# A hybrid decoder step on one Trainium2 core: the last stores, one wait of TensorE and the last sum of squares

## The chip, the cores and the metric

The kernel runs on one core of a Trainium2 chip. The metric is the device time of one execution in microseconds (us); several executions are run and their median is taken. The engines are TensorE (PE, with its weight loads PEld), VectorE (DVE), ScalarE (ACT), GpSimd (POOL) and SyncE (SP); each runs its own list of instructions in order, and they wait for one another through semaphores. DMA transfers are issued by SP or POOL here.

## The reference, cut to what matters

One inference step of a trunk of two layers (gated DeltaNet, then sparse attention), each followed by a causal ConvFFN, for 256 prompt rows and 8 x 8 sample rows, 320 token rows in all, with 1024 features. The change touches the end of it:

```python
def conv_ffn(x, buf, norm_w, w_up, conv_w, w_down):
    h = rms_norm(x, norm_w) @ w_up
    a, gate = jnp.split(h, [D_FF], axis=-1)
    a, new_buf = causal_dwconv(a, buf, conv_w)
    return (jax.nn.silu(a) * gate) @ w_down, new_buf
...
        x = x + y
        y, fb = conv_ffn(x, ffn_conv[i], ffn_norm[i], ffn_w_up[i], ffn_conv_w[i], ffn_w_down[i])
        x = x + y
        fconv_l.append(fb)
    return (rms_norm(x, final_norm), ...
```

with `rms_norm(x, w) = x * rsqrt(mean(x * x) + 1e-6) * w` over the 1024 features. The results are the normalized rows of the prompt and the samples, the last up-projected rows of each sequence (`new_buf`), and the caches of the mixers.

## The kernel before

The activations lie transposed in SBUF: `xT` holds 8 tiles (KD = 8) of 128 features x 320 tokens. Every matrix product is made of three products of rounded halves: low weights x high activations (L621), high x low (L622), high x high (L623). Weights arrive in a ring of four slots, loaded by SP (`stream`, L551, a unit as soon as the unit four before it is multiplied); ScalarE rounds a unit's high half (`high_part`, L582) and VectorE takes the low half (`low_part`, L597). `multiply_unit` is one unit of such products on TensorE.

The second feed-forward (`ffn_stage`, l = 1) multiplies 22 units up (NFT = 22 hidden tiles). For every hidden tile VectorE makes the product of the two branches (L1986), ScalarE its rounded half `hidden_hi` (L1951), VectorE the rest `hidden_lo` (L2002, counted by the semaphore `x_lo`). Beside this TensorE turns the last up-projected rows into PSUM bank 4 (`turn_tail`, L1917), ScalarE copies them to `rows` in six pieces (`copy_rows`, L1955, counted by `rows_copied`, with one count ahead), and POOL stores them (L2036, L2037). Then come the 8 units of the down projection, of 22 x 3 products each. Ahead of them TensorE waits for all the copied rows, `eng.wait_ge(rows_copied, len(ROWS) + 1)`, since the final stage will write bank 4; the products of the last two hidden tiles of the first unit also wait for their own tiles (`from_tile=NFT - 2`).

Behind each down unit j, VectorE adds it to the residual (`add_tile`, L1869), ScalarE writes the tile times the final norm's weight into `hT` (`FinalNorm.act_tile`, L3063) and the tile's squares (`square`, L472), VectorE adds these into one sum per token and partition (`add`, L479, in `rinv`). TensorE turns each weighted tile back to token rows (`pe_turn`, L3012: three transposes) one unit later. At the end (`final_stage`): three small products with a column of ones sum the squares over the partitions (L3018), ScalarE takes the root (L3032, with a table load), VectorE the reciprocal (L3039), TensorE turns the last tile, and ScalarE and VectorE copy three pairs of PSUM banks to `y`, scaled (L3027). POOL waits for each pair and stores it: two stores of 128 rows of 4 KB (L3050) and one of 64 rows (L3052), and then waits until they have landed. Each engine ends with a DRAIN and the events of the program's end (L231).

Of the kernel before, what the change touches and what calls it, by code (L numbers as in the profile page):

```python
# [29 lines left out]
P = 128  # L30
D = 1024
KD = D // P
TP, NB, TQ = 256, 8, 8
TS = NB * TQ
# [10 lines left out]
NFT = FF // P  # L45
# [35 lines left out]
SPLITS = {}  # L81
# [147 lines left out]
def build(nc, ins, outs, where, base_cols):  # L229
    ctx = ExitStack()  # L230
    with ctx:  # L231
        def sem(name):
            return ctx.enter_context(nc.semaphore(name))

        def steps(name, order, loop=False, lag=False):
            return Steps(sem(name), order, loop, lag)
# [7 lines left out]
        psum = ctx.enter_context(nc.psum_tensor("psum", [P, 8, 512], F32))  # L244
# [28 lines left out]
        rinv = space.take(T)  # L273
# [1598 lines left out]
        def ffn_stage(l, norm, next_norm):  # L1872
# [35 lines left out]
            def pe(eng):  # L1908
                def unit(i, j, from_tile=None):
                    multiply_unit(eng, up, i, j, tile, h_high, lambda k: low_rounded[:, k, :], KD, from_tile=from_tile)  # L1910

                def turn_tail(i, j, done):

                    eng.wait_ge(tail_kept, 4 * i + j + 1)
                    if j == 0:
                        eng.wait_ge(rows_copied, i + 1)
                    ins_ = eng.transpose(psum[0:nt, 4, j * P:(j + 1) * P], tails[:, j, 0:nt], ident)  # L1917
                    if done:
                        ins_.then_inc(tails_turned, 1)
                norm.pe_first_unit(eng, tile, h_high, lambda k: low_rounded[:, k, :])  # L1920
                full, rest = (NFT - 1) // 4, (NFT - 1) % 4
                with eng.Fori(0, full) as i:
                    for j in range(4):
                        unit(i, j + 1)
                        turn_tail(i, j, j == 3)
                for j in range(rest):
                    unit(full, j + 1)
                    turn_tail(full, j, False)
                turn_tail(full, rest, True)
                if l == 0:  # L1930
                    pe_add(eng, down, lambda k: hidden_hi[:, k, :], lambda k: hidden_lo[:, k, :], NFT, from_tile=NFT - 2)
                else:
                    eng.wait_ge(rows_copied, len(ROWS) + 1)
                    for j in range(8):
                        multiply_unit(eng, down, 0, j, single_tile(NFT), lambda k: hidden_hi[:, k, :], lambda k: hidden_lo[:, k, :], NFT,
                                      lanes=(1,), from_tile=NFT - 2 if j == 0 else None)
                        if j:
                            fin["pe_turn"](eng, j - 1)

# [1059 lines left out]
        def final_stage():  # L2999
            space.at = phase  # L3000
            y = space.take(3, D)
            Y_BANK = (0, 1, 4, 5, 6, 7)
            TOTAL_BANK = 2 + (UNITS["ffn_down1"][0] + 6) % 2
            y_rows = [slice(0, P), slice(P, TP), slice(T - P, T)]
            inv_rows = conv_y[0][:, 0:3]
            s = dict(pe=steps("y_turned", [f"x{k}" for k in range(KD - 1)] + ["sums", f"x{KD - 1}"]),
                     dve=steps("y_copied_dve", ["inverse", "g1", "g3", "g5"]), act=steps("y_copied_act", ["root", "g0", "g2", "g4"]))

            def pe_turn(pe, k):
                pe.wait_ge(x_hi, SPLITS["final"][0] + k + 1)  # L3010
                for tb in range(3):
                    last = pe.transpose(psum[:, Y_BANK[2 * tb + k // 4], (k % 4) * P:(k % 4 + 1) * P], hT[:, k, y_rows[tb]], ident)  # L3012
                last.then_inc(s["pe"].sem, s["pe"].step(f"x{k}"))

            def pe(eng):
                eng.wait_ge(norm_y.dve_steps.sem, norm_y.dve_steps.count(f"added{KD - 1}"))
                for tb in range(3):
                    last = eng.matmul(psum[:, TOTAL_BANK, tb:tb + 1], rinv[:, y_rows[tb]], ones[:, 0:1], start=True, stop=True)  # L3018
                last.then_inc(s["pe"].sem, s["pe"].step("sums"))
                pe_turn(eng, KD - 1)  # L3020

            def copy(eng, kind):
                for n in range(6):
                    if n % 2 == (kind == "dve"):
                        dst, src = y[:, n // 2, 512 * (n % 2):512 * (n % 2) + 512], psum[:, Y_BANK[n], :]
                        scale = inv_rows[:, n // 2:n // 2 + 1]
                        ins_ = eng.tensor_scalar(dst, src, scale, None, ALU.mult) if kind == "dve" else eng.activation(dst, src, ACT.Copy, scale=scale)  # L3027
                        ins_.then_inc(s[kind].sem, s[kind].step(f"g{n}"))

            def act(eng):  # L3030
                eng.wait_ge(s["pe"].sem, s["pe"].count("sums"))
                eng.activation(inv_rows, psum[:, TOTAL_BANK, 0:3], ACT.Sqrt, bias=eps_col, scale=1.0 / D).then_inc(s["act"].sem, s["act"].step("root"))  # L3032
                eng.wait_ge(s["pe"].sem, s["pe"].count(f"x{KD - 1}"))
                eng.wait_ge(s["dve"].sem, s["dve"].count("inverse"))
                copy(eng, "act")

            def dve(eng):
                eng.wait_ge(s["act"].sem, s["act"].count("root"))
                eng.reciprocal(inv_rows, inv_rows).then_inc(s["dve"].sem, s["dve"].step("inverse"))  # L3039
                eng.wait_ge(s["dve"].sem, s["dve"].count("inverse"))  # L3040
                eng.wait_ge(s["pe"].sem, s["pe"].count(f"x{KD - 1}"))
                copy(eng, "dve")

            def pool(eng):
                v = outs["y_prompt"].rearrange("b (t p) d -> p (b t) d", p=P)
                for tb in range(3):
                    eng.wait_ge(s["act"].sem, s["act"].count(f"g{2 * tb}"))
                    eng.wait_ge(s["dve"].sem, s["dve"].count(f"g{2 * tb + 1}"))
                    if tb < 2:
                        eng.dma_start(v[:, tb, :], y[:, tb, :]).then_inc(stored, 16)  # L3050
                    else:
                        eng.dma_start(outs["y_sample"].rearrange("b q d -> (b q) d"), y[P - TS:P, 2, :]).then_inc(stored, 16)  # L3052
                n_stored[0] += 3
                eng.wait_ge(stored, 16 * n_stored[0])
            return dict(pe=pe, pe_turn=pe_turn, act=act, dve=dve, pool=pool)


        class FinalNorm(NormAhead):


            def act_tile(self, act, k):
                self.added_x(act, k)
                act.activation(hT[:, k, :], xT[:, k, :], ACT.Copy, scale=self.weight(k)).then_inc(x_hi, 1)  # L3063
                self.square(act, k)

            def dve_adding(self, dve, kn):
                for j in range(8):
                    add_tile(dve, self.prev, j)
                    if j + 3 < 8:
                        low_part(dve, self.prev, j + 3, kn)  # L3070
                    if j:
                        self.add(dve, j)


# [13 lines left out]
        def _(sp):  # L3088
# [38 lines left out]
            nsa["stream_mixed"](sp)  # L3127
            stream(sp, "ffn_up1", ffns[1]["source"])
            stream(sp, "ffn_down1", single_source(ins["ffn_w_down"][1], NFT))

        @block.tensor
        def _(pe):
# [91 lines left out]
        @block.gpsimd  # L3224
        def _(pool):
            project, rows, mixed = nsa["pool"]
            pool.sem_inc(stage_closed, 1)
            pool_gdn_in(pool)
            for m in range(4):
                split_w1(pool, 0, m)  # L3230
            pool.drain().then_inc(stage_closed, 2)
            split_w1(pool, 0, 4)
            pool.wait_ge(stage_closed, 4 * 3)
            pool_core(pool)
            pool.drain().then_inc(stage_closed, 1)
            pool.wait_ge(stage_closed, 4 * 4)
            pool_gate_norm(pool)
            pool_core_stored(pool)
            pool.sem_inc(stage_closed, 1)
            ffns[0]["pool"](pool)  # L3240
            pool.sem_inc(stage_closed, 1)
            project(pool)
            pool.drain().then_inc(stage_closed, 1)
            pool.wait_ge(stage_closed, 4 * 7)
            pool.sem_inc(stage_closed, 1)
            rows(pool)
            mixed(pool)
            pool.sem_inc(stage_closed, 1)
            pool.wait_ge(stage_closed, 4 * 9)
            pool.sem_inc(stage_closed, 1)  # L3250
            ffns[1]["pool"](pool)
            fin["pool"](pool)


# [32 lines left out]
```

## Time and profile before

| what | value |
|---|---|
| median of 3 runs | 1562.09 us (1559.48 to 1562.47) |
| span of the profiled execution | 1561.2 us |
| instructions in it | 37037 |
| TensorE, VectorE, ScalarE, GpSimd busy | 94%, 60%, 51%, 21% |
| mean granted TensorE clock | 0.970 |

The profiled execution is one of the program on the chip. Its time is told by its span, from the first to the last instruction; the runs' times also take in what lies around the span, and the median lies 0.9 us above it. A busy share is an average over stages with different limits. The granted clock is the share of TensorE's full speed that the chip allowed. In the rows below, times are in us from the start of the span.

### The profile page before, as it was taken

Reading aid. Unit: us, or ns where it says so; the run is one execution under the profiler, and the core shown is the slowest. Engines: PE = TensorE matmul, PEld = TensorE weight load, DVE = VectorE, ACT = ScalarE, POOL = GpSimd, SP = SyncE. Lnnn points to the kernel's source line nnn. Section 1 sums busy time; section 2 is a strip of 40 time slices with the busy share of each in tenths; the row PEclk is TensorE's granted clock in tenths of the full one; section 3 lists DMA queues with packets and bytes.
Section 4 is the critical chain, followed back from the end, with each engine's and each line's share of the span. In section 5 each row is a group of like instructions: output and inputs, shape, how many; then the busy total and the mean of one; then the engine's idle time right before and its main releaser. Section 6 shows DMA issues by size and latency. Waiting matters only on the chain. (4 is left out here: it accounts for less than half of the span.)

```text
span 1561.2 us, 37037 instructions
## 1 busy us (share of the span) xinstructions
PE 1462.4 (94%) x13462; PEld 1292.1 (83%) x13462; DVE 942.8 (60%) x1812; ACT 796.6 (51%) x1604; POOL 333.8 (21%) x521
## 2 busy tenths in 40 slices
PE   6999998999989999799999999998999979999895
PEld 5999886777767777579999999995776679999895
DVE  5889454654555455574777753435776766777531
ACT  4766744575555556443454442315666654444421
POOL 0334044233364323320000000105322200000000
PEclk7999999999999999979999999999999999999998
DMA  7764363535543443255555666738566445555541
GB/s 172 232 204 151 119 120 57 103 68 108 104 102 83 74 96 75 83 127 148 150 136 157 167 154 118 238 108 264 174 194 198 147 122 136 157 138 159 140 112 34
DMA packets 287843, 211.97 MB, mean 136 GB/s; under 512 B 29712, under 2 KB 279600, under 8 KB 287297
## 3 DMA queue, kind: packets, MB, share of 16 engines
q1 hardware_dynamic: 278454, 178.42, 44.2%
q0 software_dynamic: 9248, 31.80, 7.3%
q8 instruction: 62, 1.02, 0.3%
q10 hardware_dynamic: 42, 0.44, 0.1%
q14 instruction: 37, 0.30, 0.1%
HBM read 187.76 MB, written 22.85 MB: 135 GB/s over the span
## 5 line engine op out<-in xcount | busy, mean ns | idle before, releaser
L621 PE MATMUL psum<-h_rounded,weights_low 128*128 128x320 f32 x1248 | 393.3, 315 | 1.9 <-DVE weights_low L597 1.9
L623 PE MATMUL psum<-h_rounded,weights_high 128*128 128x320 f32 x1248 | 387.7, 311 | 0.0
L622 PE MATMUL psum<-weighted_x_low,weights_high 128*128 128x320 f32 x864 | 267.4, 310 | 0.0
L621 PEld LDWEIGHTS psum<-h_rounded,weights_low 128*128 128x128 f32 x1248 | 235.6, 189 | 8.0 <-DVE weights_low L597 2.6
L623 PEld LDWEIGHTS psum<-h_rounded,weights_high 128*128 128x128 f32 x1248 | 235.4, 189 | 0.0
L597 DVE TENSOR_TENSOR weights_low<-sbuf_resident,weights_high 128x2048 fp32r<-128x2048 f32 x89 | 203.3, 2287 | 29.0 <-ACT weights_high L582 28.8
L582 ACT CAST weights_high<-sbuf_resident 128x2048 fp32r<-128x2048 f32 x90 | 170.0, 1892 | 94.1 <-PE psum L623 60.9
L1285 ACT COPY sbuf_resident<-psum 64x256 f32<-64x256 f32 x256 | 108.5, 424 | 154.1 <-PE psum L1222 151.8
L622 PEld LDWEIGHTS psum<-weighted_x_low,weights_high 128*128 128x128 f32 x864 | 166.0, 192 | 0.2
L699 DVE SCALAR_TENSOR_TENSOR sbuf_stages<-sbuf_stages,sbuf_resident 128x344 f32<-128x344 f32 (+1 forms) x184 | 105.5, 574 | 45.0 <-ACT sbuf_stages L681 41.2
L689 POOL COPY sbuf_stages<-sbuf_stages 128x2 f32<-128x2 f32 (+1 forms) x76 | 34.6, 455 | 453.9 <-DVE sbuf_stages L1998 383.7
L1710 POOL TENSOR_TENSOR turned_low<-sbuf_resident,turned_high 128x512 fp32r<-128x512 f32 x64 | 76.7, 1198 | 243.0 <-ACT turned_high L1288 243.0
L681 ACT ACTIVATE sbuf_stages<-sbuf_stages,sbuf_resident 128x336 f32<-128x336 f32 (+1 forms) x76 | 44.1, 581 | 165.0 <-DVE sbuf_stages L1998 164.0
L1242 PE MATMUL psum<-turned_high,w_low 128*128 128x504 f32 x256 | 110.1, 430 | 9.8 <-ACT turned_high L1288 9.1
L622 PE MATMUL psum<-weights_low,weights_high 128*128 128x320 f32 x384 | 119.2, 310 | 0.0
L621 PE MATMUL psum<-hidden_high,weights_low 128*128 128x320 f32 x352 | 110.7, 315 | 6.3 <-ACT sbuf_resident L1955 5.4
L622 PE MATMUL psum<-hidden_low,weights_high_wide 128*128 128x320 f32 x352 | 109.9, 312 | 0.0
L623 PE MATMUL psum<-hidden_high,weights_high_wide 128*128 128x320 f32 x352 | 109.5, 311 | 0.0
L1242 PE MATMUL psum<-turned_high,w_high 128*128 128x504 f32 x256 | 106.2, 415 | 0.8
L1869 DVE TENSOR_TENSOR sbuf_resident<-sbuf_resident,psum 128x320 f32<-128x320 f32 x24 | 11.7, 488 | 117.8 <-PE psum L623 117.8
L1242 PE MATMUL psum<-turned_low,w_high 128*128 128x504 f32 x256 | 78.6, 402 | 3.0 <-DVE sbuf_resident L1619 1.7
L622 PEld LDWEIGHTS psum<-weights_low,weights_high 128*128 128x128 f32 x384 | 73.7, 192 | 0.0
(461 smaller groups left out, 3030.7 us busy)
## 6 DMA issues: line engine op xcount, KB each, us to landing
sbuf_resident<-in_ffn_w_up_dram SPq DMA_DIRECT2D x88, 512.0 KB, 5.0
sbuf_resident<-in_gdn_w_in_dram SPq DMA_DIRECT2D x48, 512.0 KB, 4.9
sbuf_resident<-in_ffn_w_down_dram SPq DMA_DIRECT2D x32, 704.0 KB, 5.6
sbuf_resident<-in_cache_nsa_kv_dram SPq DMA_DIRECT2D x256, 64.0 KB
sbuf_stages<-in_state_gdn_s_dram POOLq DMA_DIRECT2D x16, 512.0 KB, 8.6
out_gdn_s_sample_dram<-sbuf_stages SPq DMA_DIRECT2D x16, 512.0 KB, 4.2
sbuf_resident<-in_gdn_w_out_dram SPq DMA_DIRECT2D x16, 512.0 KB, 5.1
sbuf_stages<-in_cache_nsa_kv_dram POOLq DMA_DIRECT2D x64, 128.0 KB, 2.9
```

Source lines behind the costliest of these rows:

```text
L582: act.copy(dst[:, 0:kn * P], slot(w)[:, 0:kn * P]).then_inc(hi_done, 1)
L597: eng.tensor_tensor(ring_lo[w % RING][:, 0:kn * P], sl, hi[:, 0:kn * P], ALU.subtract).then_inc(lo_done, 1)
L621: pe.matmul(out, w_lo, x_hi_tile, start=first, stop=False)
L622: pe.matmul(out, w_hi, x_lo_tile, start=False, stop=False)
L623: return pe.matmul(out, w_hi, x_hi_tile, start=False, stop=last)
L681: return act.activation(y[:, 0:n_out], xp[:, 0:n_out], ACT.Copy, scale=tap)
L689: pool.tensor_copy(tail[:, 0:hist], xp[:, TP:TP + hist])
L699: dve.scalar_tensor_tensor(out=y[:, 0:n_out], in0=xp[:, n:n + n_out], scalar=taps(n), in1=y[:, 0:n_out], op0=ALU.mult, op1=ALU.add).then_i ...
L1242: last = pe.matmul(psum[:, H_BANK[t], 0:4 * NC2], weights[:, t * P:(t + 1) * P], rows, start=(m == 0 and half == 0 and part == "low_weight ...
L1285: last = act.copy(dst, src)
L1710: return pool.tensor_tensor(turned_low[m % TURNED], turned[m % TURNED], turned_high[m % TURNED], ALU.subtract)
L1869: dve.tensor_tensor(xT[:, j, :], xT[:, j, :], bank(name, j, 1)[:, 0:T], ALU.add).then_inc(lane_free[1], 1)
```

## The change

Four edits:

- The first unit of the second down projection no longer waits for the copied rows, but for the first 20 tiles of `hidden_lo`; the wait for the rows stands behind the second unit, ahead of the first turn of the final stage.
- The squares of the last tile are not added by VectorE. TensorE opens the three sums with a product of the identity and three columns of zeros (`pick_cols`), adds the sums of the first seven tiles, waits for the last square and adds it by three more products.
- For the last tile ScalarE squares before it writes the weighted copy.
- The three final stores are issued by SP, behind its last weight loads, with a semaphore of their own, `y_stored`; SP waits for their landing, and POOL's part ends with its stores of the copied rows.

```diff
@@ ffn_stage, pe
-                    eng.wait_ge(rows_copied, len(ROWS) + 1)
+                    eng.wait_ge(x_lo, SPLITS[down][0] + NFT - 2)
                     for j in range(8):
                         multiply_unit(eng, down, 0, j, single_tile(NFT), lambda k: hidden_hi[:, k, :], lambda k: hidden_lo[:, k, :], NFT,
                                       lanes=(1,), from_tile=NFT - 2 if j == 0 else None)
+                        if j == 1:
+                            eng.wait_ge(rows_copied, len(ROWS) + 1)
                         if j:
                             fin["pe_turn"](eng, j - 1)
@@ final_stage
             def pe(eng):
-                eng.wait_ge(norm_y.dve_steps.sem, norm_y.dve_steps.count(f"added{KD - 1}"))
+                eng.wait_ge(norm_y.dve_steps.sem, norm_y.dve_steps.count(f"added{KD - 2}"))
+                eng.matmul(psum[:, TOTAL_BANK, 0:3], ident, pick_cols[:, 0:3], start=True, stop=False)
                 for tb in range(3):
-                    last = eng.matmul(psum[:, TOTAL_BANK, tb:tb + 1], rinv[:, y_rows[tb]], ones[:, 0:1], start=True, stop=True)
+                    eng.matmul(psum[:, TOTAL_BANK, tb:tb + 1], rinv[:, y_rows[tb]], ones[:, 0:1], start=False, stop=False)
+                eng.wait_ge(norm_y.act_steps.sem, norm_y.act_steps.count(f"square{KD - 1}"))
+                for tb in range(3):
+                    last = eng.matmul(psum[:, TOTAL_BANK, tb:tb + 1], conv_y[(KD - 1) % 2][:, y_rows[tb]], ones[:, 0:1], start=False, stop=(tb == 2))
                 last.then_inc(s["pe"].sem, s["pe"].step("sums"))
                 pe_turn(eng, KD - 1)
...
-            def pool(eng):
+            def store(eng):
...
                     if tb < 2:
-                        eng.dma_start(v[:, tb, :], y[:, tb, :]).then_inc(stored, 16)
+                        eng.dma_start(v[:, tb, :], y[:, tb, :]).then_inc(y_stored, 16)
                     else:
-                        eng.dma_start(outs["y_sample"].rearrange("b q d -> (b q) d"), y[P - TS:P, 2, :]).then_inc(stored, 16)
-                n_stored[0] += 3
-                eng.wait_ge(stored, 16 * n_stored[0])
+                        eng.dma_start(outs["y_sample"].rearrange("b q d -> (b q) d"), y[P - TS:P, 2, :]).then_inc(y_stored, 16)
+                eng.wait_ge(y_stored, 16 * 3)
@@ FinalNorm
                 self.added_x(act, k)
+                if k == KD - 1:
+                    self.square(act, k)
                 act.activation(hT[:, k, :], xT[:, k, :], ACT.Copy, scale=self.weight(k)).then_inc(x_hi, 1)
-                self.square(act, k)
+                if k < KD - 1:
+                    self.square(act, k)
...
-                    if j:
+                    if 0 < j < KD - 1:
                         self.add(dve, j)
@@ block.sync, behind the last weights
+            fin["store"](sp)
@@ block.gpsimd
-            fin["pool"](pool)
```

Where the instructions stand, first on TensorE at the start of the down projection, before (`ffn1_rows_copied` is the wait for the rows, `activations_low_part_done` the one for `hidden_lo`):

```order
L623 MATMUL psum<-h_rounded,weights_high_54 128x320
L1917 MATMUL psum<-sbuf_resident,sbuf_stages 18x128 [waits ffn1_rows_copied,ffn1_tail_kept]
L1917 MATMUL psum<-sbuf_resident,sbuf_stages 18x128 [waits ffn1_tail_kept]
L621 MATMUL psum<-hidden_high,weights_low_51 128x320 [waits lane1_banks_free,weights_low_part_done,ffn1_rows_copied]
L622 MATMUL psum<-hidden_low,weights_high_wide_59 128x320
```

and now:

```order
L623 MATMUL psum<-h_rounded,weights_high_54 128x320
L1917 MATMUL psum<-sbuf_resident,sbuf_stages 18x128 [waits ffn1_rows_copied,ffn1_tail_kept]
L1917 MATMUL psum<-sbuf_resident,sbuf_stages 18x128 [waits ffn1_tail_kept]
L621 MATMUL psum<-hidden_high,weights_low_51 128x320 [waits lane1_banks_free,weights_low_part_done,activations_low_part_done]
L622 MATMUL psum<-hidden_low,weights_high_wide_59 128x320
```

The order is the same; only the last of the three waits of the first product is another one.

On ScalarE at the end of the program, before (L472 squares, L3063 and now L3071 write the weighted tile):

```order
L3063 ACTIVATE sbuf_resident<-sbuf_resident 128x320 [waits lane1_banks_free]
L472 ACTIVATE sbuf_stages<-sbuf_resident 128x320 [waits norm_final_added]
L3032 ACT_TABLE_LOAD
L3032 ACTIVATE sbuf_stages<-psum,sbuf_stages 128x3 [waits y_turned]
L3027 ACTIVATE sbuf_stages<-psum,sbuf_stages 128x512 [waits y_copied_dve,y_turned]
```

and now:

```order
L472 ACTIVATE sbuf_stages<-sbuf_resident 128x320 [waits norm_final_added,lane1_banks_free]
L3071 ACTIVATE sbuf_resident<-sbuf_resident 128x320
L3039 ACT_TABLE_LOAD
L3039 ACTIVATE sbuf_stages<-psum,sbuf_stages 128x3 [waits y_turned]
L3034 ACTIVATE sbuf_stages<-psum,sbuf_stages 128x512 [waits y_copied_dve,y_turned]
```

The square and the weighted copy have changed places; the table load stays behind both.

On POOL at the end, before:

```order
L690 COPY sbuf_stages<-sbuf_stages 128x16
L2036 DMA out_ffn_conv_prompt_dram<-sbuf_resident 2x2816 [waits ffn1_rows_copied]
L2037 DMA out_ffn_conv_sample_dram<-sbuf_resident 16x2816
L3050 DMA out_y_prompt_dram<-sbuf_stages 128x1024 [waits y_copied_dve,y_copied_act,stored]
L3050 DMA out_y_prompt_dram<-sbuf_stages 128x1024 [waits y_copied_dve,y_copied_act]
L3052 DMA out_y_sample_dram<-sbuf_stages 64x1024 [waits y_copied_dve,y_copied_act]
L231 UNCONDITIONAL_BRANCH [waits stored]
```

and now the end of SP's list, which ended with the weight loads:

```order
L551 DMA sbuf_resident<-in_ffn_w_down_dram 128x11x128
L559 REGISTER_ALU
L559 COMPARE_AND_BRANCH
L3057 DMA out_y_prompt_dram<-sbuf_stages 128x1024 [waits y_copied_dve,y_copied_act] x2
L3059 DMA out_y_sample_dram<-sbuf_stages 64x1024 [waits y_copied_dve,y_copied_act]
L231 UNCONDITIONAL_BRANCH [waits y_stored]
```

The three stores have gone from POOL, whose list now ends with L2037's counterpart, to SP.

## Rows read from the trace of the kernel before

**Rows 1.** The page: the span, and TensorE's busy time and instructions.

```profile
span 1561.2 us, 37037 instructions
...
PE 1462.4 (94%) x13462; PEld 1292.1 (83%) x13462; DVE 942.8 (60%) x1812; ACT 796.6 (51%) x1604; POOL 333.8 (21%) x521
```

**Rows 2.** Timeline, 1448 to 1481: start, us, engine, line, count [idle before <- releaser].

```profile
1448.86 3.08 DVE L597 TENSOR_TENSOR weights_low<-sbuf_resident,weights_high_wide 128x2816 fp32r<-128x2816 f32 x1
...
1454.92 0.38 PE L1917 MATMUL psum<-sbuf_resident,sbuf_stages 128*18 128x128 f32 x2
...
1455.35 1.10 DVE L2002 SCALAR_TENSOR_TENSOR hidden_low<-sbuf_stages,hidden_high 128x320 fp32r<-128x320 f32 x2
...
1457.84 2.53 ACT L582 CAST weights_high_wide<-sbuf_resident 128x2816 fp32r<-128x2816 f32 x1
1457.97 0.49 DVE L2002 SCALAR_TENSOR_TENSOR hidden_low<-sbuf_stages,hidden_high 128x320 fp32r<-128x320 f32 x1 [0.53 <-ACT hidden_high L1951]
1460.28 0.36 ACT L1955 COPY sbuf_resident<-psum 18x256 f32<-18x256 f32 x1
1460.41 6.09 DVE L597 TENSOR_TENSOR weights_low<-sbuf_resident,weights_high_wide 128x2816 fp32r<-128x2816 f32 x2 [1.95 <-ACT weights_high_wide L582]
...
1460.69 0.64 PE L621 MATMUL psum<-hidden_high,weights_low 128*128 128x320 f32 x1 [5.39 <-ACT sbuf_resident L1955]
...
1472.85 0.49 DVE L1869 TENSOR_TENSOR sbuf_resident<-sbuf_resident,psum 128x320 f32<-128x320 f32 x1 [6.35 <-PE psum L623]
...
1472.99 30.96 SPq L551 DMA_DIRECT2D sbuf_resident<-in_ffn_w_down_dram  x8
...
1480.17 2.54 ACT L582 CAST weights_high_wide<-sbuf_resident 128x2816 fp32r<-128x2816 f32 x1 [5.87 <-DMA sbuf_resident<-in_ffn_w_down_dram]
```

**Rows 3.** Busy time by stretch, with the granted clock (PEclk).

```profile
core 0: us, PE busy (x) PEld busy (x) DVE busy (x) ACT busy (x) POOL busy (x), PEclk, DMA share, GB/s
...
1458.60:1460.60 2.00, 0.00 (x0) 0.00 (x0) 0.19 (x1) 2.00 (x3) 0.00 (x0) 0.51 1.22 292
1460.70:1465.40 4.70, 4.70 (x18) 4.70 (x19) 4.70 (x2) 4.70 (x2) 1.03 (x2) 0.50 0.55 99
...
1473.00:1540.00 67.00, 67.00 (x461) 66.98 (x460) 20.88 (x18) 16.67 (x18) 0.00 (x0) 1.00 0.34 87
```

**Rows 4.** Timeline of the end, 1543 to 1549.

```profile
1543.44 0.56 ACT L3063 ACTIVATE sbuf_resident<-sbuf_resident 128x320 f32<-128x320 f32 x1 [9.13 <-DVE sbuf_resident L1869]
...
1544.38 1.28 ACT L3032 ACT_TABLE_LOAD   x1
...
1544.94 0.83 PE L3018 MATMUL psum<-sbuf_resident 128*128 128x1 f32 x6 [1.74 <-DVE sbuf_resident L479]
...
1546.32 2.07 DVE L3027 TENSOR_SCALAR sbuf_stages<-psum,sbuf_stages 128x512 f32<-128x512 f32 x3
...
1547.68 1.17 POOL L3050 DMA_DIRECT2D out_y_prompt_dram<-sbuf_stages  x2 [85.71 <-ACT sbuf_stages L3027]
1548.94 0.54 POOL L3052 DMA_DIRECT2D out_y_sample_dram<-sbuf_stages  x1
```

**Rows 5.** DMA issues: tensors, queue, count, KB each, median us from issue to landing.

```profile
sbuf_stages<-in_x_sample_dram SPq DMA_DIRECT2D x1, 256.0 KB, 6.2
...
out_y_sample_dram<-sbuf_stages POOLq DMA_DIRECT2D x1, 256.0 KB, 4.5
```

**Rows 6.** The line L1160 (SP's 16 stores of 512 KB): landing.

```profile
DMA to landing us min/median/max: 3.2/4.2/5.6
```

**Rows 7.** By line, L231 and L3243: DRAINs, ns min/median/max, first and last start.

```profile
L231 SPq DRAIN  x1: 7/7/7, 1504.2 to 1504.2; - x1
...
L231 POOLq DRAIN  x1: 7400/7400/7400, 1553.6 to 1553.6; - x1
...
L3243 POOLq DRAIN  x1: 6973/6973/6973, 987.5 to 987.5; - x1
```

**Rows 8.** Timeline of a stop of TensorE near 1251, and the stretch behind it.

```profile
1251.54 0.52 PE L2638 MATMUL psum<-sbuf_resident 128*128 128x128 f32 x3 [1.00 <-ACT sbuf_resident L2708]
...
1251.60:1255.00 3.40, 3.16 (x112) 2.42 (x113) 1.90 (x8) 2.15 (x6) 0.00 (x0) 1.00 0.06 19
```

More of the change, by code:

```diff
@@ L3005, in final_stage @@
             inv_rows = conv_y[0][:, 0:3]
+            y_stored = sem("y_stored")
             s = dict(pe=steps("y_turned", [f"x{k}" for k in range(KD - 1)] + ["sums", f"x{KD - 1}"]),
@@ L3049, in pool @@
                     if tb < 2:
-                        eng.dma_start(v[:, tb, :], y[:, tb, :]).then_inc(stored, 16)
+                        eng.dma_start(v[:, tb, :], y[:, tb, :]).then_inc(y_stored, 16)
                     else:
-                        eng.dma_start(outs["y_sample"].rearrange("b q d -> (b q) d"), y[P - TS:P, 2, :]).then_inc(stored, 16)
-                n_stored[0] += 3
-                eng.wait_ge(stored, 16 * n_stored[0])
-            return dict(pe=pe, pe_turn=pe_turn, act=act, dve=dve, pool=pool)
+                        eng.dma_start(outs["y_sample"].rearrange("b q d -> (b q) d"), y[P - TS:P, 2, :]).then_inc(y_stored, 16)
+                eng.wait_ge(y_stored, 16 * 3)
+            return dict(pe=pe, pe_turn=pe_turn, act=act, dve=dve, store=store)
         class FinalNorm(NormAhead):
```

## The prediction

> **What bounds the kernel now.** I read the page first [rows 1]: TensorE is busy for 94% of a span of 1561.2 us, so a change can gain only where TensorE stands still or runs slowly, or after its last product. The last 110 us hold two such places. The timeline [rows 2] shows the first: TensorE ends the two turns of L1917 at 1454.92 + 0.38 = 1455.30 and starts its next product at 1460.69, 5.39 us later, released by ScalarE's copy in L1955. That copy ends at 1460.28 + 0.36 = 1460.64 because ScalarE first casts weights for 2.53 us. Nothing that the product reads is that late: its weights' low half (L597) is done at 1448.86 + 3.08 = 1451.94, and the very last tile of hidden_low (L2002) at 1457.97 + 0.49 = 1458.46. The view by stretches [rows 3] adds the clock: it falls while TensorE stands still, and just after the restart it is 0.50 (1.2 GHz), where TensorE gets through only 18 products in 4.70 us, and later 1.00 (2.4 GHz), with 461 in 67.0 us.
>
> The second place is the end [rows 4]. The three pairs of output copies on VectorE and ScalarE run from 1546.32 to 1548.39, one pair every 0.69 us, and POOL issues the last store at 1548.94. It lands 4.5 us later [rows 5], at 1553.4, and the span ends at 1561.2. The line of the program's end [rows 7] shows what fills the rest: a DRAIN of 7.40 us on POOL, from 1553.6 to 1561.0, then 0.24 us of events.
>
> **The change, part by part.** The sum is made against the profiled span of 1561.2 us; the median of the runs, 1562.1, lies 0.9 above it, and I carry that distance over.
>
> *TensorE starts the second down projection sooner.* The wait for the copied rows gives way to one for twenty tiles of hidden_low (SPLITS + NFT - 2). The first L2002 of the pair at 1455.35 [rows 2] is the twentieth: two more follow, the second of the pair and the one at 1457.97. It takes about 0.48 us (the pair 1.10 with a wait between), so the new wait ends at 1455.83. With the 0.05 us that TensorE took after the copy it restarts at 1455.88 and not 1460.69: **4.8 us**. The waits left inside the unit cost nothing: tile 20 is due 60 products later, 60 x 0.145 = 8.7 us, near 1464.6, and the last tile was there at 1458.46.
>
> *The clock.* The stop shrinks from 5.39 to 0.58 us. A stop of 1.00 us before 1251.54 is followed by a stretch at clock 1.00 [rows 8], so I take it that this one is too. The 18 slow products are 4.70 / 18 = 0.261 us apart, the fast ones 67.0 / 461 = 0.145: 18 x 0.116 = 2.1 us. From the other side, the first unit took from 1460.69 to the addition at 1472.85 [rows 2], 12.2 us, against 66 x 0.145 = 9.6 and some 0.3 of latency: 2.3 us. I take **2.2**.
>
> *Does this lead of 7.0 us last?* Unit 0 now ends near 1465.8. Unit 1 needs its low half, the first of the two L597 from 1460.41, done by 1463.5: 2.3 us of cover. Unit 2 needs the second, done at 1466.5, near 1475.5. VectorE is busy with it until 1466.5, so the first addition comes 0.7 us after the unit's end; what it feeds, the first turn, is due at 1475.5. SP loads unit 4 when unit 0 has ended (1472.99); its cast then began at 1480.17 [rows 2], for a unit that starts after three more, 1472.85 + 3 x 9.6 = 1501.7 at the earliest, so some 20 us of slack move along. The wait for the rows now stands before the first turn, at 1475.5, and the rows are copied at 1460.64: nothing, and the unit queued behind it waits for nothing else. POOL's two stores of those rows don't move.
>
> *The last square on TensorE.* ScalarE squares before it writes the weighted copy, VectorE's last addition of squares goes, and TensorE gets four more small operands. Three took 0.83 us [rows 4], so seven take 1.9. The first four, 1.1 us, can start at 1543.2, where TensorE was idle for 1.74 us, and run beside VectorE and ScalarE; the other three then end near 1545.2 and not 1545.77. But ScalarE's own order is square, copy, table load, root: square and copy still fill 1543.44 to 1544.38, the load of 1.28 us still ends at 1545.66, and the sums came only 0.11 us after that. So of 0.6 us on TensorE **0.1 us** reaches the end (nothing at the least). The last turn runs behind the sums and ends near 1545.7; its readers start at 1546.2.
>
> *SP issues the last stores.* The first pair of copies is done near 1547.05 and POOL's store starts at 1547.68, 0.6 us later [rows 4]. SP's queue is quicker: its load at 1472.99 starts 0.14 us after the addition that waits for the same product [rows 2]. SP's loads are all issued by 1472.99 + 30.96 = 1503.95, so nothing is queued ahead of the stores, and nothing waits behind them. The third store would start at 1548.55. How long this shape takes to land from SP is not shown. SP's stores of 512 KB landed in 3.2 to 5.6 us, median 4.2 [rows 6]; the same shape as a load, 256 KB right behind 1024 KB, in 6.2 [rows 5]. The stores are nearer, and this one has two others ahead of it: I take 4.3, so 1552.85. The ends are 3.2 (1.1 us better) and 6.2 (1.9 worse).
>
> *The drain.* POOL's final DRAIN now follows its stores of the rows, issued after 1460.64, so even 7.4 us of it is over 70 us before the end. SP's own DRAIN took 7 ns at 1504.2 [rows 7], 0.3 us after its last load was issued, and no landing in [rows 5, 6] is under 3.2 us. So the end would come 0.3 us of events after 1552.85. From the last copy to the end: before 1561.24 - 1548.39 = 12.85 us; after 0.16 + 4.3 + 0.3 = 4.8. **8.1 us**, between 6.2 and 9.2.
>
> Sum: 4.8 + 2.2 + 0.1 + 8.1 = 15.2 us. 1562.1 - 15.2 = **1546.9 us**.
>
> **The rivals.**
> *A, the last waiter pays.* The 7.4 us may belong to whoever waits for the last store. For it: another DRAIN of POOL, at 987.5, took 6.97 us [rows 7], so the long one is no accident of the end. Against it: SP's 7 ns. Then the tail gains 8.1 - 7.4 = 0.7 us and the whole 7.8: 1554.3 us. The Trainium skill, page "DMA: Bandwidth & Descriptors", section "Issuing engines are not separate DMA queues", says that the choice of the issuing engine saves only the sequencer's time to start a transfer; by that the time would be this rival's, 1554.3. [...]
> *B, the clock drops all the same.* If it is 0.50 from 1458.6 to 1465.4 as before [rows 3], 6.8 / 0.261 = 26 products lose 0.116 us each, 3.0 us: 1549.9 us. For it: the clock did fall in this place before. Against it: the stop of 1.00 us.
> *C, slower.* The clock falls at the early restart and stays at 0.50 through the down projection. Its 8 x 66 = 528 products then lose 0.116 us each, 61 us: 1546.9 + 61 = 1608 us. It decides from 15.2 / 0.116 = 131 slow products, 34 us, on. Against it: before, 4.8 us of the same work brought the clock back [rows 3].
> *D, no change.* The first unit is held by something as late as the copy, and A holds as well: 1562.1 - 0.8 = 1561.3 us. Against it: all its operands are there by 1458.46.
>
> **How the numbers follow.** Forecast 0.82, A 0.08, B 0.06, C 0.02, D 0.02. The forecast's own range is 1544.5 to 1549.3: the landing gives -1.1 and +1.9, and the runs shown differ by up to 3.0 us. Reaching to B and its spread makes it 1544 to 1551; A, C and D, 0.12 in all, stay out. A measurement can tell about 0.2%, 3.1 us, from no change. Faster: forecast, A and B, 0.96; same: D, 0.02; slower: C, 0.02.
>
> **What would show it.** Right: TensorE stands still for about 0.6 us before the first product of the down projection and its clock is 1.00 right through; SP's stores start within 0.2 us of the copies; POOL's final DRAIN stands near 1465; the span ends 0.3 us after the last landing; the root follows the table load at once. Wrong: a DRAIN of microseconds on SP (A), a stretch at 0.50 after the restart (B, C), a first turn that waits for the copied rows, or a third store that lands over 6.2 us after its issue.

## The result and the profile after

The median of four runs fell from 1560.78 us (1557.90 to 1562.47) to 1544.12 us (1543.57 to 1549.41): ratio 0.990, 95% interval 0.988 to 0.992. The profiled execution of the changed kernel is the one of 1543.57 us. The page of the changed kernel, its span and TensorE's line, as in [rows 1]:

```profile
span 1541.7 us, 37054 instructions
...
PE 1456.3 (94%) x13470; PEld 1287.3 (83%) x13470; DVE 942.1 (61%) x1811; ACT 796.6 (52%) x1604; POOL 331.7 (22%) x518
```

The two spans differ by 19.5 us, more than the medians. The last turn of the copied rows ends at 1455.30 before [rows 2] and at 1450.93 + 0.38 = 1451.31 after, so 4.0 us of it lie upstream, where both kernels run the same instructions. In the other profiles below that turn ended anywhere from 1448.9 to 1454.6; the times of whole runs hold this scatter, the stretches behind the turn don't. So the effects from here on are measured from the end of that turn to the end of the span: 105.94 us before and 90.38 us after, **15.56 us less**.

The timeline of the changed kernel around the start of the second down projection, as in [rows 2]:

```profile
1450.93 0.38 PE L1917 MATMUL psum<-sbuf_resident,sbuf_stages 128*18 128x128 f32 x2
...
1451.36 1.10 DVE L2004 SCALAR_TENSOR_TENSOR hidden_low<-sbuf_stages,hidden_high 128x320 fp32r<-128x320 f32 x2
...
1451.89 0.41 PE L621 MATMUL psum<-hidden_high,weights_low 128*128 128x320 f32 x1 [0.58 <-DVE hidden_low L2004]
...
1453.98 0.49 DVE L2004 SCALAR_TENSOR_TENSOR hidden_low<-sbuf_stages,hidden_high 128x320 fp32r<-128x320 f32 x1 [0.53 <-ACT hidden_high L1953]
...
1456.30 0.35 ACT L1957 COPY sbuf_resident<-psum 18x256 f32<-18x256 f32 x1
1456.42 6.09 DVE L597 TENSOR_TENSOR weights_low<-sbuf_resident,weights_high_wide 128x2816 fp32r<-128x2816 f32 x2 [1.95 <-ACT weights_high_wide L582]
...
1462.43 0.48 DVE L1869 TENSOR_TENSOR sbuf_resident<-sbuf_resident,psum 128x320 f32<-128x320 f32 x1
...
1471.65 0.49 DVE L1869 TENSOR_TENSOR sbuf_resident<-sbuf_resident,psum 128x320 f32<-128x320 f32 x1 [5.73 <-PE psum L623]
```

The stop is 0.58 us instead of 5.39, and its releaser is a tile of hidden_low (now L2004), no longer the copy (now L1957), which ends 4.8 us after TensorE has gone on. The first addition starts as VectorE ends the two low halves, at 1462.43; the second waits for TensorE again, so that delay costs nothing. The stretches with the granted clock, as in [rows 3]:

```profile
core 0: us, PE busy (x) PEld busy (x) DVE busy (x) ACT busy (x) POOL busy (x), PEclk, DMA share, GB/s
...
1451.90:1457.00 5.10, 5.10 (x34) 5.10 (x35) 2.45 (x5) 4.01 (x7) 0.05 (x1) 1.00 0.96 250
1457.00:1462.00 5.00, 5.00 (x36) 5.00 (x35) 5.00 (x2) 4.54 (x2) 0.98 (x2) 1.00 0.44 74
1464.00:1531.00 67.00, 67.00 (x461) 66.97 (x460) 19.53 (x17) 15.74 (x16) 0.00 (x0) 1.00 0.33 85
```

The clock stays at 1.00 (2.4 GHz): 34 products in 5.10 us just behind the restart, where before it was 18 in 4.70. The timeline of the end, as in [rows 4]:

```profile
1532.53 0.47 ACT L472 ACTIVATE sbuf_stages<-sbuf_resident 128x320 f32<-128x320 f32 x1 [9.13 <-DVE sbuf_resident L1869]
1532.91 0.54 ACT L3071 ACTIVATE sbuf_resident<-sbuf_resident 128x320 f32<-128x320 f32 x1
...
1533.06 0.83 PE L3025 MATMUL psum<-sbuf_resident,sbuf_stages 128*128 128x1 f32 x6
1533.47 1.28 ACT L3039 ACT_TABLE_LOAD   x1
...
1534.77 0.27 ACT L3039 ACTIVATE sbuf_stages<-psum,sbuf_stages 128x3 f32<-128x3 f32 x1
...
1535.28 2.07 DVE L3034 TENSOR_SCALAR sbuf_stages<-psum,sbuf_stages 128x512 f32<-128x512 f32 x3
...
1536.10 1.02 SPq L3057 DMA_DIRECT2D out_y_prompt_dram<-sbuf_stages  x2
1537.42 0.54 SPq L3059 DMA_DIRECT2D out_y_sample_dram<-sbuf_stages  x1
```

TensorE has the sums at 1533.06 + 0.83 = 1533.89, but the root waits for ScalarE's table load until 1534.75. SP issues the third store 0.08 us after the last copy (1537.34). Its landing, and the DRAINs of POOL and SP at the program's end, as in [rows 5, 7]:

```profile
out_y_sample_dram<-sbuf_stages SPq DMA_DIRECT2D x1, 256.0 KB, 3.9
```

```profile
L231 POOLq DRAIN  x1: 7155/7155/7155, 1460.9 to 1460.9; - x1
...
L231 SPq DRAIN  x1: 7/7/7, 1541.5 to 1541.5; - x1
```

POOL's DRAIN still takes 7.16 us, but it is over 73 us before the end; SP's takes 7 ns, and the span ends 0.39 us after the landing at 1541.30.

### The profile page after: what moved, and what is told of

It is laid out like the page before. It is cut to its first block and busy times, and to the rows that moved or that the text cites. A ratio compares the mean times of both kernels' runs of the same rounds, so it can differ in the third digit from the quotient of the medians.

```text
span 1541.7 us, 37054 instructions
## 1 busy us (share of the span) xinstructions
PE 1456.3 (94%) x13470; PEld 1287.3 (83%) x13470; DVE 942.1 (61%) x1811; ACT 796.6 (52%) x1604; POOL 331.7 (22%) x518
```

## The experiments

e1 to e4 ran on one chip (median of the kernel before 1560.92 us), e5 to e8 on a second (1560.07) and e9 to e11 on a third (one run, 1563.55). Kernels that ran once (e3 to e6 and e9 to e11) are judged by their stretches, since single runs differ by several us.

All stretches in us: from the last turn of the copied rows to the last down product, from there to the last output copy, from there to the end of the span.

| kernel | to the last product | to the last copy | to the end | sum |
|---|---|---|---|---|
| before | 87.58 | 5.51 | 12.85 | 105.94 |
| changed | 80.66 | 5.37 | 4.35 | 90.38 |
| e1_wait | 80.65 | 5.51 | 12.99 | 99.15 |
| e2_store | 87.83 | 5.51 | 4.35 | 97.69 |
| e3_square | 87.98 | 5.37 | 12.79 | 106.15 |
| e4_busy | 85.47 | 5.51 | 12.94 | 103.92 |
| e5_pool_none | 80.65 | 5.37 | 4.35 | 90.37 |
| e6_pool_late | 80.65 | 5.37 | 6.33 | 92.35 |
| e7_both | 79.80 | 4.53 | 4.35 | 88.68 |
| e8_after | 80.67 | 5.37 | 4.34 | 90.38 |
| e9_two_drains | 80.65 | 5.37 | 4.35 | 90.37 |
| e10_early_drain | 80.67 | 5.37 | 5.57 | 91.61 |
| e11_sp_waits | 80.66 | 5.37 | 8.92 | 94.95 |

**e1_wait**: of the change only the wait, put into the kernel before.

```diff
-                    eng.wait_ge(rows_copied, len(ROWS) + 1)
+                    eng.wait_ge(x_lo, SPLITS[down][0] + NFT - 2)
...
+                        if j == 1:
+                            eng.wait_ge(rows_copied, len(ROWS) + 1)
```

> The kernel before with the edit of the first down unit's wait alone; POOL still stores. Measured on a stretch that the mixers ahead can't shift: from the end of TensorE's last turn of the copied rows (1455.30 before) to the end of its last down product (1542.88 before), 87.6 us before. My theory, two terms: the wait ends 4.8 us sooner and the first unit runs at full clock, 2.2 us, so 80.6 us, TensorE's stop 0.6 us, the clock 1.00 through the stage, the last copies to the end unchanged at 12.8 us, the time about 7.0 us below before. Rival B (the clock falls all the same): 83.6 us with a stretch at 0.50. Rival C: over 100 us.

Measured: median 1554.49 us against 1560.92, ratio 0.9955 (0.9939 to 0.9971). The stop is 0.59 us and the first stretch 6.93 us shorter; the others stay within 0.14 us. The end keeps POOL's DRAIN behind the last store:

```profile
L231 POOLq DRAIN  x1: 7400/7400/7400, 1540.6 to 1540.6; - x1
```

**e2_store**: only the last three stores, in the kernel before.

```diff
-            def pool(eng):
+            def store(eng):
...
+            fin["store"](sp)
...
-            fin["pool"](pool)
```

> The kernel before with the final stores on SP alone. Measured from the end of the last output copy (1548.39 before) to the span's end, 12.85 us before. My theory (the long DRAIN belongs to POOL's own stores): about 4.5 us, SP's DRAIN in ns, POOL's long DRAIN right behind its stores of the copied rows and hidden, the time about 8.4 us below before. Rival A (whoever waits for the last store pays the 7.4 us, so that the choice of the engine saves only the start of the transfers): about 12 us, with a DRAIN of microseconds on SP, the time 0.7 us below before. The start of the down projection stays as before, with the 5.4 us stop.

Measured: median 1551.89 us against 1560.92, ratio 0.9944 (0.9923 to 0.9964). The stop of 5.39 us is as before; from the last copy to the end it is 4.35 us and not 12.85: 8.50 us, of which the landing (3.97 us after the last copy, 5.02 with POOL's store) is 1.05 and the time behind the landing the other 7.44. SP's DRAIN takes 7 ns, and POOL's, 7155 ns, lies at 1463.4 under the down projection.

**e3_square**: only the last square, in the kernel before.

```diff
-                    last = eng.matmul(psum[:, TOTAL_BANK, tb:tb + 1], rinv[:, y_rows[tb]], ones[:, 0:1], start=True, stop=True)
+                    eng.matmul(psum[:, TOTAL_BANK, tb:tb + 1], rinv[:, y_rows[tb]], ones[:, 0:1], start=False, stop=False)
+                eng.wait_ge(norm_y.act_steps.sem, norm_y.act_steps.count(f"square{KD - 1}"))
```

> The kernel before with the last square on TensorE alone. Measured from the end of the last down product to the end of the last output copy, 5.51 us before. My theory: the sums are ready some 0.7 us sooner, but the table load binds, so 5.4 us, and the root starts right behind the load. A rival without that bound: 4.8 us, the whole 0.7 us reaches the copies.

Measured: from the last product to the last copy 5.37 us and not 5.51, as in the changed kernel: 0.14 us. TensorE has the sums 0.98 us sooner after its last product (0.7 expected), so the table load hides more than was thought. In the time of the one run (1562.44 us against a median of 1560.92) the gain is not to be seen.

**e4_busy**: the kernel before, with its wait for the copied rows, and ahead of it 32 products whose results nothing reads, so that TensorE does not stand still.

```diff
+                    eng.wait_ge(x_lo, SPLITS[down][0] + NFT - 2)
+                    eng.wait_ge(lo_done, UNITS[down][0] + 1)
+                    w = hi_wide[UNITS[down][0] % RING]
+                    for n in range(32):
+                        eng.matmul(psum[:, 7, 0:T], single_tile(NFT)(w, n % 20, 1), hidden_hi[:, n % 20, :], start=True, stop=True)
                     eng.wait_ge(rows_copied, len(ROWS) + 1)
```

> The kernel before with 32 more products on TensorE into an unused bank, ahead of the wait for the copied rows, which stays; they fill about 4.7 us of the 5.4 us stop and change no output. It takes the clock apart from the wait. My theory: the clock stays at 1.00, the first real product starts at the same 5.4 us behind the last turn, and the stretch from the last turn to the last down product is 87.6 - 2.2 = 85.4 us. If the slow products were not due to the stop: 87.6 us, with 0.50 behind the restart as before.

The timeline of this kernel's TensorE, and two stretches behind its first real product (columns as above):

```profile
1449.45 4.96 PE L1937 MATMUL psum<-hidden_high,weights_high_wide 128*128 128x320 f32 x32 [0.59 <-DVE hidden_low L2007]
1454.26 0.42 PE L621 MATMUL psum<-hidden_high,weights_low 128*128 128x320 f32 x1
```

```profile
1454.20:1460.00 5.80, 5.80 (x41) 5.74 (x40) 5.80 (x2) 4.91 (x3) 1.02 (x2) 1.00 0.42 75
1460.00:1466.00 6.00, 6.00 (x42) 6.00 (x42) 1.77 (x3) 0.93 (x2) 0.00 (x0) 1.00 0.06 17
```

The real work starts as late as before, behind the copy, but at clock 1.00. The stretch to the last product is 85.47 us, where 85.4 was expected. From its first product to its last TensorE took 80.07 us, against 82.19 in the kernel before: the low clock alone cost 2.1 us, and the stop itself the rest of e1's 6.93, 4.8. In e2 and e3, which keep the stop, the same work took 82.43 and 82.59 us, so the price of the low clock varies, from 2.1 to 2.5 us. The one run took 1554.46 us; its last turn came early, at 1448.87 against 1455.30 before.

**e5_pool_none**: the changed kernel, the stores of the copied rows by SP too.

```diff
-                eng.dma_start(outs["ffn_conv_prompt"][l].rearrange("b w c -> (b w) c"), rows[0:FP, :]).then_inc(stored, 16)
...
+            last_rows = sem("last_rows_stored")
+            ffns[1]["store_rows"](sp, last_rows)
```

> The changed kernel, with the two stores of the second feed-forward's copied rows issued by SP as well, so that POOL issues no transfer in the last 300 us and only SP does. Theory (the long DRAIN is POOL's way of finishing transfers that it issued itself not long before): POOL's final DRAIN now is far shorter than the 7.16 us it took 0.2 us after its last landing in the changed kernel, and stands near 1451. Rival (the 7.2 us belong to the end of POOL's program, whatever it issued): it takes 7.2 us again. By both it ends over 70 us before the last store lands, so the stretch from the last output copy to the end of the span stays at 4.35 us (4.2 to 4.6), and the whole time is that of the changed kernel, 1544 us (1543 to 1550).

The program's end on POOL in this kernel:

```profile
L231 POOLq DRAIN  x1: 7366/7366/7366, 1448.3 to 1448.3; - x1
```

My theory fell: POOL had issued no transfer since 1213, over 230 us before, and its DRAIN took as long. The 4.35 us at the end are as expected by both theories; the time of the one run, 1542.49 us, lies 0.5 us below the range expected.

**e6_pool_late**: the changed kernel, POOL's end held back until the first output copy.

```diff
+            def late(eng):
+                eng.wait_ge(s["act"].sem, s["act"].count("g0"))
...
+            fin["late"](pool)
```

> The changed kernel, with one wait more ahead of POOL's end: for ScalarE's first output copy. POOL issues what it issued (the two stores of the copied rows, landed some 75 us earlier), but its final DRAIN now begins near 1536. Theory (the DRAIN costs POOL some 7.2 us at whatever time it comes after its own transfers): POOL's DRAIN ends 7.2 us after the first output copy, that is 7.2 - 1.4 = 5.8 us after the last, and the stretch from the last output copy to the end of the span is 5.9 to 6.2 us where the changed kernel has 4.35: 1545.7 us. Rival (what the DRAIN waits for is settled by itself within some us of the landing, or depends on the store just landed): the DRAIN takes well under 1 us and the stretch stays at 4.35 us: 1544 us.

```profile
L231 POOLq DRAIN  x1: 7155/7155/7155, 1536.7 to 1536.7; - x1
```

The DRAIN takes its 7155 ns, to the nanosecond, 76 us later, and from the last copy to the end it is 6.33 us (5.9 to 6.2 expected); it began 0.26 us after the copy that released it. So what the DRAIN pays for did not age in 76 us. The run took 1546.10 us (1545.7 expected).

**e9_two_drains**: e6, with a DRAIN of POOL written out behind its stores of the copied rows.

```diff
             ffns[1]["pool"](pool)
+            pool.drain()
+            fin["late"](pool)
```

> The changed kernel with POOL's end held back until ScalarE's first output copy, as before, and with one DRAIN of POOL written out right after the copied rows have landed, some 75 us earlier. Theory F (a DRAIN on POOL costs some 7.2 us whenever it comes): both take 7.2 us, and the stretch from the last output copy to the end of the span stays at 6.33 us, as with the held-back end alone: 1546 us. Theory G (a DRAIN clears what POOL's work before it has left behind, and this does not age away): the first takes 7.2 us, the second well under 1 us, and the stretch is 4.35 us: 1544 us.

The two DRAINs, the written one and that of the program's end:

```profile
L3265 POOLq DRAIN  x1: 7155/7155/7155, 1458.4 to 1458.4; - x1
...
L231 POOLq DRAIN  x1: 46/46/46, 1533.9 to 1533.9; - x1
```

Theory G holds: the first pays, the second takes 46 ns, and the stretch at the end is 4.35 us again. The run took 1541.36 us (1544 expected).

**e10_early_drain**: the changed kernel with POOL issuing the last stores again, behind a written DRAIN.

```diff
-            fin["store"](sp)
...
             ffns[1]["pool"](pool)
+            pool.drain()
+            fin["store"](pool)
```

> The changed kernel with its last three stores given back to POOL, and with one DRAIN of POOL written out ahead of its wait for the output copies, where it lies beside TensorE's down projection. Theory F (7.2 us whenever it comes): the final DRAIN takes 7.2 to 7.4 us after the landing, and from the last output copy to the end it is 12.9 us, as with POOL's stores in the kernel before: 1552.6 us. Theory G (a DRAIN clears what was left behind; three stores leave little): the final DRAIN takes under 2 us, and the stretch is 5.1 for the landing of POOL's store and 0.4 to 2.2 after it, 5.5 to 7.3 us: 1545.2 to 1547 us.

```profile
L3261 POOLq DRAIN  x1: 7155/7155/7155, 1459.2 to 1459.2; - x1
...
L231 POOLq DRAIN  x1: 287/287/287, 1540.8 to 1540.8; - x1
```

With POOL as issuer and waiter the end takes 5.57 us, not 12.85: behind a DRAIN under cover, three stores leave 287 ns to the last one. The run took 1543.01 us, below the 1545.2 to 1547 expected, while the stretch lies in its range of 5.5 to 7.3. SP's route is still 1.22 us shorter, of which 0.90 is the landing (3.96 us after the last copy against 4.86).

**e11_sp_waits**: the changed kernel, POOL issues the last stores and SP waits for them.

```diff
-            fin["store"](sp)
+            fin["stored"](sp)
...
+            fin["store"](pool)
```

> The changed kernel with its last three stores issued by POOL again, while SP alone waits for their landing, so that POOL goes to its end as soon as it has issued the third. If the DRAIN does not need the landings, it begins 1.1 us after the last output copy and ends 7.2 to 7.4 us later: from the last copy to the end of the span it is 8.6 to 8.9 us, between the 4.35 of the changed kernel and the 12.9 of POOL's own wait, 1548.4 us. Rival (the DRAIN lasts until POOL's transfers have landed and then takes its 7.2 us): the stretch stays at 12.9 us, 1552.6 us.

```profile
L231 POOLq DRAIN  x1: 7825/7825/7825, 1539.2 to 1539.2; - x1
...
L231 SPq DRAIN  x1: 7/7/7, 1543.5 to 1543.5; - x1
```

The DRAIN runs beside the stores' flight, and the end takes 8.92 us. So the 12.85 us of before were the landing and the DRAIN one after the other. The DRAIN is 0.4 us longer than the 7.40 of before, and the stretch so just above the 8.6 to 8.9 expected. For the first 0.2 us of this DRAIN POOL was still issuing the third store; the rest stays open. The run took 1548.93 us (1548.4 expected).

**e7_both** and **e8_after**, on one chip: the changed kernel without its two left-over stops, and unaltered.

```diff
-                    eng.wait_ge(x_lo, SPLITS[down][0] + NFT - 2)
+                    eng.wait_ge(x_lo, SPLITS[down][0] + NFT - 3)
...
-                                      lanes=(1,), from_tile=NFT - 2 if j == 0 else None)
+                                      lanes=(1,), from_tile=NFT - 3 if j == 0 else None)
...
+                if k == KD - 2:
+                    act.activation(pick_cols[:, 2 * VH - 2:2 * VH - 1], eps_col, ACT.Sqrt)
```

> The changed kernel with its two left-over stops taken away: the first unit of the second down projection waits for 19 tiles of the low half instead of 20 before its first product (and for the rest from tile 19 on), and a tiny square root on ScalarE between the seventh and the last square pulls ScalarE's table load ahead of the last residual addition. If the stops were read rightly: TensorE's stop before the first down product shrinks from 0.58 to about 0.05 us, and from the last down product to the last output copy it is 4.5 us where it was 5.37 (the root then follows the sums at once). Together 1.4 us less than the changed kernel: 1542.7 us against 1544.1, with a ratio to the kernel before of 0.988 to 0.9895. Rival: the table load is put off to the root again, or something else is as late (the last turn, the reciprocal): then the second stretch stays at 5.4 us and only 0.5 us are gained.

> The changed kernel itself, unaltered, on the same chip as the version with the two stops taken away. By both theories as in the first comparison: ratio 0.990 (0.988 to 0.992) to the kernel before, median near 1544 us, 0.58 us of stop before the first down product, 5.37 us from the last down product to the last output copy, 4.35 us from there to the end.

The timelines of ScalarE at the end and of TensorE at the start of the down projection in e7_both:

```profile
1523.38 1.28 ACT L3075 ACT_TABLE_LOAD   x1
...
1533.88 0.26 ACT L3039 ACTIVATE sbuf_stages<-psum,sbuf_stages 128x3 f32<-128x3 f32 x1 [0.47 <-PE psum L3025]
```

```profile
1451.75 0.38 PE L1917 MATMUL psum<-sbuf_resident,sbuf_stages 128*18 128x128 f32 x2
1451.88 0.39 PE L621 MATMUL psum<-hidden_high,weights_low 128*128 128x320 f32 x1
```

The table load lies beside the last unit, and the root now waits for the sums. The stop before the down projection is gone (0.05 us expected): the first product starts at 1451.88, 0.25 us before the last turn is through (1451.75 + 0.38 = 1452.13). So the stretch to the last product is 0.86 us shorter, and the one to the last copy, 4.53 us (4.5 expected), 0.84 us: together 1.70 us, where 1.4 was expected. The medians of five runs don't show it: 1544.43 us (ratio 0.9903, 0.9888 to 0.9917, where 0.988 to 0.9895 was expected) and 1544.42 us (0.9904, 0.9888 to 0.9920), with single runs from 1541.9 to 1547.3. So the gain is shown in the trace and not in the time. e8_after repeats the first result: 15.65 us below the median of before on that chip, 1560.07.

## Why the prediction was right, and where its sizes were off

- **Earlier start, 4.8 us.** 5.39 - 0.58 = 4.81, with the releaser that was named. e1 has it alone.
- **The clock, 2.2 us.** 6.92 - 4.81 = 2.1 in the changed kernel, and 2.1 by e4, in which the real products wait as long but TensorE does not stand still; with the scatter of e2 and e3, 2.1 to 2.5. The granted clock was 1.00 all through, so rivals B and C fell (and D with the stop of 0.58 us): after 5.39 us of standing still it was 0.50 (1.2 GHz), after 0.58 it was not.
- **The lead lasts.** The first addition came 0.55 us after its unit's last product (which ended at 1461.88) because VectorE was busy, where 0.7 was forecast, and the second 0.03 us after its own; the first turn did not wait for the rows.
- **The square, 0.1 us.** 0.14, in the changed kernel and in e3, and for the reason given: ScalarE's table load hides the rest. The rest was mis-sized: the seven operands took 1.75 us from 0.16 us after the last product, where 1.9 from 0.3 was forecast, so the sums came 0.97 us sooner and not 0.6. e7 shows what the load hid, 0.84 us.
- **The stores and the DRAIN, 8.1 us: mis-sized, 8.50.** The step that was off is the landing: 4.3 us were taken, between 3.2 and 6.2, and it was 3.88; the store started 0.08 and not 0.16 us after the copy, and 0.39 us followed the landing, not 0.3.
- **The sum.** 15.2 forecast, 15.56 in the stretches. The forecast of 1546.9 us lay 2.8 above the median: 0.4 of this is the sum, 1.3 the baseline (1562.1 was carried over; the median of before's four runs is 1560.8), and the remaining 1.1 lies within the spread of either kernel's runs.
- **Rival A**, that the last waiter pays, fell with SP's 7 ns. But what was said for and against it read the DRAIN wrongly. The one at 987.5 [rows 7], taken as a sign that POOL's is always long, has another cause: in the changed kernel it runs from 987.6 for 6.98 us, to 994.6, and a transfer that POOL issued at 979.0 took 15.3 us to land, until 994.3. That DRAIN waited for a landing: in every kernel here it ended 0.30 us after the same transfer's landing, whatever its length (6.87 to 6.98 us). The length of the one at the end goes with the transfers issued since the DRAIN before (e6, e9, e10; the last section has the counts), and it would have cost POOL's own stores little, had it been paid earlier (0.29 us in e10).

The Trainium skill ("DMA: Bandwidth & Descriptors", "Issuing engines are not separate DMA queues") says that transfers end up on the same 16 DMA engines whichever engine started them, and that starting them from several engines saves only the sequencer's time. Read as a rule for the time of the whole program it gave rival A's 1554.3 us, and the measurement, 1544.12, decides against this reading, since the issuer also decided whose DRAIN came last. For the transfers alone the trace comes nearer to it. In e10, where POOL's old transfers are paid for as in the changed kernel, the last landing came 0.90 us later after the last copy than by SP: 0.80 of this is the later start of the third store (0.88 against 0.08 us after the copy), and 0.10 the time in flight. Between the kernel before and e2 the start makes 0.47 of 1.05 us, and the flight the other 0.58.

## What to carry to other kernels

Look at what stands between the last landing and the end of the span: a long DRAIN of POOL there went away here when another engine issued and awaited the last stores, and when POOL got a DRAIN earlier, under other work. Put a wait directly ahead of the first instruction that needs it; in front of TensorE a stop of 5 us cost 7, because the clock fell with it. When an operation is moved to shorten an engine's tail, see first which engine's chain ends last there: here a table load kept 0.84 us that the moved additions seemed to hold.

## What was not expected of the hardware

The DRAIN at the end of POOL's work grew with the number of transfers that POOL had issued since its last DRAIN, about 81 ns each; their size (16 KB to 2 MB) and age made no difference that these runs show. In the changed kernel there were 88 behind the DRAIN at 987.6; the lines of POOL from 995 on (three of eleven, the other eight with one transfer each):

```profile
L2172 POOL DMA_DIRECT2D sbuf_stages<-in_cache_nsa_kv_dram x64 | 34.6, 540 | 98.7 <-PE psum L2505 61.3 <-PE psum L2513 24.9 <-issue 9.9
L2176 POOL DMA_DIRECT2D sbuf_stages<-in_cache_nsa_win_dram x8 | 6.1, 757 | 1.7 <-issue 1.7
L2351 POOL DMA_DIRECT2D out_win_sample_dram<-sbuf_stages x8 | 4.0, 511 | 0.0
```

| kernel | transfers since the last DRAIN | DRAIN, ns | above 46, per transfer |
|---|---|---|---|
| e9, second | 0 | 46 | |
| e10, second | 3 | 287 | 80.3 |
| changed, e2, e6, e7, e8, e9 and e10 first | 88 | 7155 | 80.8 |
| before, e1, e3, e4 | 91 | 7400 | 80.8 |

For the 86 of e5 the same price gives 46 + 86 x 80.8 = 6995 ns where 7366 were measured; there POOL's last small copies were still running for some 0.3 us when the DRAIN began. That the price is one per transfer is read from these four counts only, and two earlier DRAINs of the changed kernel limit it. At 644.4 POOL had issued 16 transfers, all landed by 629.6, which would be 1.3 us; the DRAIN took 3.28 us, but three operations of POOL were still running until 647.50, and it ended 0.17 us after them. At 987.6 there had been 6 since, 0.5 us by the price, and it ended 0.3 us after the landing that it waited for. If such a price was due there, most of it ran beside the operations and the landing, and then the 0.3 us of copies would not explain e5's surplus. Which holds, and what POOL does in that time, stays open.
